# Freeing a weight ring's slots by quarters in a hybrid decoder block

## The diff under test

TensorE's last product on a group raises a new semaphore `w_spent` after its contraction tiles 1, 3 and 5, and SyncE waits for each quarter of the old group apart before it loads that quarter of the new one; the fourth quarter waits for the whole product, as before. Groups 18 and 19 and the first two are loaded as before. The last input product of a half now runs tile by tile over both of its outputs at once, so that its quarters are spent in turn. Three loads move ahead in the order of the steps: that of the gates' weights ahead of "IE", and those of the next half's first two groups ahead of the products "Q" and "Z".

```diff
-    s = [..., ("LA", p, 0), ("WD", g + 2)] + input_steps(p, PAST)
-    s += [("W", g + 2), ("WD", g + 3), ("W", g + 3), ("Q", p), ("WD", g + 4), ("W", g + 4), ("Z", p), ("WD", g + 5)]
+    s = [..., ("LA", p, 0), ("WD", g + 2)] + input_steps(p, PAST, [("WD", g + 3)])
+    s += [("W", g + 2), ("W", g + 3), ("WD", g + 4), ("Q", p), ("W", g + 4), ("WD", g + 5), ("Z", p)]
...
             def w_dma(n):
-                if n >= 2:
+                if n >= 18:
                     sp.wait_ge(*products_done(FREE_AFTER[n]))
                 for i in range(PIECES):
+                    if 2 <= n < 18:
+                        last = i == PIECES - 1
+                        sp.wait_ge(*(products_done(FREE_AFTER[n]) if last else (S["w_spent"], (PIECES - 1) * (n - 2) + i + 1)))
                     ks_ = slice(PIECE * i, PIECE * i + PIECE)
                     sp.dma_start(w_raw[slot(n)][:, ks_, :], w_all[n, :, ks_, :]).then_inc(w_landed[slot(n)][i], 16)
...
+            def spent(last, k):
+                if k % PIECE == PIECE - 1 and k < KT - 1:
+                    last.then_inc(S["w_spent"], 1)
...
                     last = nc.tensor.matmul(dst, a_lo, b_hi, start=False, stop=(k == KT - 1))
+                    if last_use:
+                        spent(last, k)
...              # the same in products, and in forgets for j == PAST and z == 1
-                if j == 0 and b == 0:
-                    last = products(dsts, ..., 4 * p + 1)
+                if j == 0 and b == 0 or j == PAST and b == 1:
+                    last = products(dsts, ..., 4 * p + 1 if j == 0 else None, j == PAST)
...              # last_use is set for the last product on each of groups 0 to 15
```

More of the change, by code:

```diff
@@ L62, in block_steps @@
     g = 4 * p
-    s = [("F", p, 0, PAST), ("S", p, PAST - 1), ("F", p, 1, PAST), ("LA", p, 0), ("WD", g + 2)] + input_steps(p, PAST)
-    s += [("W", g + 2), ("WD", g + 3), ("W", g + 3), ("Q", p), ("WD", g + 4), ("W", g + 4), ("Z", p), ("WD", g + 5)]
+    s = [("F", p, 0, PAST), ("S", p, PAST - 1), ("F", p, 1, PAST), ("LA", p, 0), ("WD", g + 2)] + input_steps(p, PAST, [("WD", g + 3)])
+    s += [("W", g + 2), ("W", g + 3), ("WD", g + 4), ("Q", p), ("W", g + 4), ("WD", g + 5), ("Z", p)]
     return s
@@ L256, in build @@
         names = """const_landed ident_ready fb_read lb_landed lb_step lb_ready w_hi_done w_ready sq_done rstd_done diag_done
-            rb_mm u_done xh_done xl_even_done xl_odd_done near_done f_mm f_read kd_ready kt_mm kt_hi kt_read i_mm i_hi_done i_read s_mm s_kept q_mm q_sig q_ready
+            rb_mm u_done w_spent xh_done xl_even_done xl_odd_done near_done f_mm f_read kd_ready kt_mm kt_hi kt_read i_mm i_hi_done i_read s_mm s_kept q_mm q_sig q_ready
             z_mm z_sig z_done lev_ready lev_mm lev_read  u_mm st_ready o_mm osq_done rs_done o_done tri_landed
@@ L496, in _, with product @@
         def _(pe):
-            def product(dst, lhs, rhs, new_group=None):
+            def spent(last, k):
+                if k % PIECE == PIECE - 1 and k < KT - 1:
+                    last.then_inc(S["w_spent"], 1)
+            def product(dst, lhs, rhs, new_group=None, last_use=False):
                 for k in range(KT):
@@ L505, in product, with products @@
                     last = nc.tensor.matmul(dst, a_lo, b_hi, start=False, stop=(k == KT - 1))
+                    if last_use:
+                        spent(last, k)
                 return last
-            def products(dsts, lhs, rhs, group):
+            def products(dsts, lhs, rhs, group, last_use=False):
                 for k in range(KT):
@@ L557, in forgets @@
                             last.then_inc(S["f_mm"], 1)
+                    if j == PAST and z == 1:
+                        spent(last, k)
             def turn_keys(p, z, j):
@@ L576, in inputs @@
                 dsts = [bank[2 + b][:, i * GC:i * GC + GC] for i in range(2)]
-                if j == 0 and b == 0:
-                    last = products(dsts, lambda i, k: state_tile(j, tiles[i], k), lambda i, k: w(k), 4 * p + 1)
+                if j == 0 and b == 0 or j == PAST and b == 1:
+                    last = products(dsts, lambda i, k: state_tile(j, tiles[i], k), lambda i, k: w(k), 4 * p + 1 if j == 0 else None, j == PAST)
                 else:
@@ L603, in queries @@
                 last = products([bank[2][:, z * HALF:z * HALF + HALF].rearrange("p (g a) -> p g a", g=2) for z in range(2)], lambda z, k: w[z](k),
-                                lambda z, k: own_block(k), 4 * p + 2)
+                                lambda z, k: own_block(k), 4 * p + 2, True)
                 last.then_inc(S["q_mm"], 1)
@@ L610, in gates @@
                 last = products([bank[3][:, qt * GC:qt * GC + GC] for qt in range(Q_TILES)], lambda qt, k: block_run((2 * qt + 1) * P, k),
-                                lambda qt, k: w(k), 4 * p + 3)
+                                lambda qt, k: w(k), 4 * p + 3, True)
                 last.then_inc(S["z_mm"], 1)
@@ L677, in values @@
                     for dst, t in zip(dsts, tiles):
-                        last = product(dst, lambda k: key_tile(t, k), w)
+                        last = product(dst, lambda k: key_tile(t, k), w, None, b == PAST + 2)
                 last.then_inc(S["v_mm"], 1)
@@ L699, in keys @@
                 else:
-                    last = product(bk[:, 0:HALF + NEAR], wk, lambda k: (bh[:, k, HALF:BLK], bl[:, k, HALF:BLK]))
+                    last = product(bk[:, 0:HALF + NEAR], wk, lambda k: (bh[:, k, HALF:BLK], bl[:, k, HALF:BLK]), None, z == 1)
                 if z == 1:
@@ L709, in at_queries @@
                     last = product(key_banks(n)[z][:, 0:HALF].rearrange("p (g a) -> p g a", g=2), w_of(group, slice(P * z, P * z + P)), own_block,
-                                   group if z == 0 else None)
+                                   group if z == 0 else None, z == 1)
                 last.then_inc(S["k_mm"], 1)
```

## The computation

```python
u = rms_norm(h, norm_w[layer])
proj = jnp.einsum('bsd,dc->bsc', u, w_in[layer])
hg_q, hg_f, hg_i, hg_z, at_q, at_k, at_v, at_z = jnp.split(proj, split_points, axis=-1)
o_hg = hgrn2_mixer(hg_q, hg_f, hg_i, lb)                 # then rms, gain, * silu(hg_z)
for window, dilation in ((128, 1), (512, 4), (2048, 16)):
    o_i, lse_i = dilated_window_attention(rope(at_q), rope(at_k), at_v, window, dilation)
...                                                      # mixed by softmax of lse, * silu(at_z)
h = h + jnp.einsum('bsc,cd->bsd', jnp.concatenate([o_hg, o_at], -1), w_out[layer])
return rms_norm(h, final_norm_w)
```

## The kernel as it stood

| | before |
|---|---|
| time, median of 3 runs | 562.24 us |
| the profiled execution's own time | 567.51 us |
| its span, slowest core (core 3) | 565.7 us |
| spans of the 8 cores | 549.3 to 565.7 us |
| mean granted TensorE clock, by core | 0.958 (core 3) to 0.981 |
| busy on core 3: TensorE matmul, VectorE, ScalarE, GpSimd | 513.2, 283.1, 195.6, 149.9 us |
| chain that ended last: PE / DMA / DVE | 80% / 6% / 6% |
| weight pieces: 80 loads of 256 KB, issue to landing | 5.5 us median |

### Profiler output for the unedited kernel

One profiled execution on the slowest core, in us unless ns is written; L12 is line 12 of the kernel. 1 busy time (PEld: TensorE's weight loads), 2 busy tenths in 40 slices (PEclk: granted clock), 3 DMA queues, 4 the chain that ended last, 5 costly groups with the idle time before them and its releaser, 6 DMA issues.

```text
span 565.7 us, 8790 instructions; the slowest of 8 cores (549.3 to 565.7 us)
## 1 busy us (share of the span) xinstructions
PE 513.2 (91%) x3596; PEld 481.5 (85%) x3596; DVE 283.1 (50%) x587; ACT 195.6 (35%) x364; POOL 149.9 (27%) x146
## 2 busy tenths in 40 slices
PE   0499899996989999999797999999989998999995
PEld 0389899996889888999797998997989997898895
DVE  0858775700494295410166472086534046877613
ACT  4375545511322111121321120032221247666541
POOL 1653030423530000103351022033320302323371
PEclk9999999999887998999897798999999999999998
DMA  8978270026300000002630022346546993200411
GB/s 225 324 236 262 68 231 1 1 75 147 107 26 2 0 1 2 1 0 75 187 94 0 1 75 75 131 128 198 175 148 173 246 234 131 74 2 1 122 66 74
DMA packets 29847, 58.31 MB, mean 103 GB/s; under 512 B 3184, under 2 KB 10992, under 8 KB 29552
## 3 DMA queue, kind: packets, MB, share of 16 engines
q1 hardware_dynamic: 29808, 57.76, 34.9%
HBM read 47.52 MB, written 6.55 MB: 96 GB/s over the span
## 4 chain that ended last, share of the span: by engine, by line
PE 80%; DMA 6%; DVE 6%; ACT 3%; POOL 2%; issue 1%; SPq 1%; DVEq 0%; POOLq 0%; ACTq 0%
PE bank L503 12%; PE bank L504 12%; PE bank L505 12%; PE bank L553 5%; PE bank L555 5%; PE bank L554 5%; DMA w_raw<-in_w_all 5%; PE bank L743 3%; PE bank L763 3%; PE bank L639 3%; PE bank L515 2%; PE bank L517 2%; PE bank L516 2%; DMA xtok<-in_x_tok 2%; PE bank L781 2%; PE bank L594 1%
## 5 line engine op out<-in xcount | busy, mean ns | idle before, releaser
L990 POOL TENSOR_TENSOR w_lo<-w_raw,w_hi 128x512 fp32r<-128x512 f32 x80 | 102.6, 1311 | 175.1 <-ACT w_hi L824 175.0
L824 ACT CAST w_hi<-w_raw 128x512 fp32r<-128x512 f32 x80 | 47.2, 620 | 72.3 <-DMA w_raw<-in_w_all 71.5
L503 PE MATMUL bank<-w_hi,xh 128*128 128x256 f32 x224 | 66.2, 296 | 3.0 <-DVE v_lo L1072 3.0
L504 PE MATMUL bank<-w_lo,xh 128*128 128x256 f32 x224 | 65.3, 292 | 0.0
L505 PE MATMUL bank<-w_hi,xl 128*128 128x256 f32 x224 | 65.2, 291 | 0.0
L503 PEld LDWEIGHTS bank<-w_hi,xh 128*128 128x128 f32 x224 | 45.1, 201 | 3.3 <-DVE v_lo L1072 3.2
L504 PEld LDWEIGHTS bank<-w_lo,xh 128*128 128x128 f32 x224 | 45.0, 201 | 0.0
L505 PEld LDWEIGHTS bank<-w_hi,xl 128*128 128x128 f32 x224 | 45.0, 201 | 0.0
L553 PE MATMUL bank<-xh,w_hi 128*128 128x512 f32 x96 | 39.8, 415 | 2.9 <-POOL xl L990 2.9
L503 PE MATMUL bank<-w_hi,bh 128*128 128x256 f32 (+1 forms) x144 | 42.1, 292 | 0.0
L504 PE MATMUL bank<-w_lo,bh 128*128 128x256 f32 (+1 forms) x144 | 41.8, 290 | 0.0
(11 more groups left out here) (217 smaller groups left out, 1413.2 us busy)
## 6 DMA issues: line engine op xcount, KB each, us to landing
w_raw<-in_w_all SPq DMA_DIRECT2D x80, 256.0 KB, 5.5
xtok<-in_x_tok SPq DMA_DIRECT2D x16, 512.0 KB, 8.8
x_raw<-in_x_cols SPq DMA_DIRECT2D x12, 512.0 KB, 10.9
ks<-keys SPq DMA_DIRECT2D x16, 336.0 KB, 11.2
keys<-turned SPq DMA_DIRECT2D x8, 512.0 KB, 4.2
b_raw<-in_x_cols SPq DMA_DIRECT2D x2, 1024.0 KB, 13.3
qd<-turned SPq DMA_DIRECT2D x16, 128.0 KB, 3.8
tab<-in_rope SPq DMA_DIRECT2D x1, 1344.0 KB, 6.5
```

What stands on the lines that cost most here:

```text
L503: nc.tensor.matmul(dst, a_hi, b_hi, start=(k == 0), stop=False)
L504: nc.tensor.matmul(dst, a_hi, b_lo, start=False, stop=False)
L824: nc.scalar.copy(w_hi[slot(n)][:, ks_, :], w_raw[slot(n)][:, ks_, :]).then_inc(S["w_hi_done"], 1)
L990: return nc.gpsimd.tensor_tensor(dst, a, b, op)
```

## Expected

TensorE, busy for 91% of the span, was taken to bound the kernel. Waits of 14.5 us plus clock of 7.5 us made 22.0 us; less 5 us, this gave 545 us, 17 us less, range 537 to 553 us.

## Timing with the edit

Change in run time: -1.5%.

The changed kernel takes 554.7 us (median of 4 runs, 553.17 to 555.24) against 563.3 us before (four runs): a ratio of 0.985, 95% interval 0.980 to 0.990. That is 8.6 us less, half of the forecast 17 us, and just above the range of 537 to 553 us. Some executions of any of these kernels show cores of one die at a lower granted clock (down to 0.92 and less) and can take over 10 us longer; the ratios leave them out.

What follows compares the result with a forecast made beforehand.

Steps and rivals of the forecast that it cites:

- The forecast's 22 us: On the slowest core: 14.5 us of TensorE's waits for weights plus 7.5 us of lost clock, 22.0 us to gain.
- All five waits for weights go: TensorE's five waits for the low part of a new group vanish as reloads start earlier: 14.5 us.
- That GpSimd is not short there: At the first half's two waits for weights, bandwidth and GpSimd are not short; the reload starts too late. No size.
- With no idle stretch ahead TensorE keeps the full clock: Behind the four larger waits for weights, the clock stays full instead of falling to 0.50 to 0.66: 7.5 us.
- 5 us come off: Deduction by judgement: other cores wait less, and VectorE's level chain after the second wait holds TensorE: 5 us.
- The signals cost nothing: The signals cost nothing visible; the quarters are issued singly, off the path.
- the moved steps take the small transfers from the front of the loads: Two small transfers no longer precede the reloads, so a landing of 6.53 us fits under the next product.
- The way to the other side: Early pieces crowd the queues, delaying small transfers of inputs and gates; TensorE waits, clock falls: 568 us; slower 0.03.

## Looking back

### Why the prediction was too high

**The main cause.** The change did remove the waits for weights, but the time fell only from 563.3 to 554.7 us, for two reasons. The forecast's 22 us were read on the one core that lost most; the mean core had 16.6 us to gain, 10.6 of waits and 6.0 of clock. And VectorE's chain on the recurrence's levels became the wait that ends last and took about 6.3 us of these back: once TensorE ran ahead, it stood at the level products, TensorE's products on what that chain prepares, up to 2.6 us at a time, once in each half, 3.9 us a core, and lost 2.4 us a core more of clock away from the weights (10.7 to 13.1). About 10 us are left by this sum; the mean span of the eight cores fell by 9.1 us (556.0 to 546.9). That the chain is the cause was shown by moving two parts of it ahead, the first into time in which VectorE was idle (6.2 and 4.2 us on core 1): the changed kernel then took 544.5 us, its waits at the level products were gone, and its mean span was 7.3 us shorter, 3.9 us of it these waits and 2.2 us clock. The kernel before gains nothing from the same move (563.0 us, ratio 0.998).

**All five waits for weights go, 14.5 us.** The mechanism held: 11.2 us a core became 0.6. This term and the next were mis-sized, since both were read from core 3, the slowest core of an execution of 567.5 us, whose span stood 9.7 us above the mean of the eight; in 25 other executions of that kernel the slowest core stood 5.5 us above (median). Together they were 16.6 us on the mean core and not 22.0. That core did fall by 15.5 us (565.7 to 550.2), but the time is that of whichever core is slowest, and the slowest after the change, core 1, had fallen by only 8.8 us (562.1 to 553.3). That GpSimd is not short there does not fit the rows of the two stretches of the first half, in which GpSimd was busy for 6.00 of 6.00 and 3.00 of 3.00 us; the waits went all the same, and at most 0.5 us of waiting for weights is left there on any core.

**With no idle stretch ahead TensorE keeps the full clock, 7.5 us.** As a net gain this step failed. The clock is full where it was low behind the weights (1.00 at the same four times on core 3), 6.0 us on the mean core, but span x (1 - clock) fell by only 3.5 us a core, 16.6 to 13.1. After the change the granted clock was 0.66 over 10 us and 0.61 over 13 us behind the two new waits on core 1, and 0.57 over 8 us among level products ahead of which TensorE had not waited at all. These products, many of 32 columns, are often followed by a low clock without a wait of their own: in the kernel before after 24 of 32 sets (four on each core), and after 29 of 32 in the kernel without any of these waits, which keeps 9.8 us a core of that loss. Where it came behind one of the two new waits it lasted longer, 6.8 to 13.7 us against 3.4 to 6.8 us after the same sets before. Both levels, 1.2 and 2.4 GHz, are as the Trainium skill has them (TensorE: Matmul & The Clock Gate, Part 1: The HAM clock gate), and the 0.50 over 6 us before and the 1.00 after on core 3 agree.

**5 us come off: other cores wait less, and VectorE's long chain will hold TensorE at the next step, so part of one wait returns.** This term was too small: the first of its two reasons was worth 5.4 us (22.0 less 16.6) and the second 6.3 us, 11.7 us together. VectorE's chain was named, but only for the first half. From the gates on it runs there for 16.7 to 18.1 us after the change (16.5 to 17.8 before), and TensorE without its waits needs about 17 (5.6 for the next forgets and 5.8 for each of two products on inputs). The second half was missed, and its cause is another: the weights that come earlier are split earlier on GpSimd, beside the end of the chain. VectorE's last four operations took 0.95 us together before and 5.3 us after on core 1, and six of the eight cores then waited 2.4 to 2.6 us. With that split held until the chain was done the four were short again, the wait was gone on every core, and the kernel took 550.3 us. The Trainium skill (SBUF — State Buffer, "SBUF: two separate sides") says that VectorE and GpSimd share a pair of ports, and that an operation of VectorE's on two inputs in SBUF, or in a mode that uses two ports, and one of GpSimd's hold it against each other for a whole instruction; the trace agrees, as VectorE's operations of 0.16 to 0.29 us took 1.23 to 1.39 us each, one for each of GpSimd's of 1.29 us. In the first half, too, GpSimd's split runs beside the chain, before and after the change (on core 1 five of its first operations took 7.0 us after and 2.4 before, three later ones 1.0 us after and 4.2 before); what holding that split would bring was not tested.

**The signals cost nothing; the moved steps take the small transfers from the front of the loads.** No wait shows a cost of the signals, though it was not measured apart. The moved steps were the greater half: with the loads moved ahead and each slot still freed as a whole the kernel took 558.8 us, with 4.4 us of waits for weights left a core. With slots freed by quarters and the loads in their old places it took 568.2 us, 0.7% slower than before: SyncE still stood at the transfer of inputs, 10.5 us of waits for weights stayed, and the second half's new wait of 2.5 us came on top.

**The way to the other side,** small transfers crowded out by the early pieces, is not what took the gain back: with the loads left as early as they were and only VectorE's order changed, the kernel fell to 543.8 us.

That was with the chain's first part alone ahead of its old place, 10.9 us less than with the change alone. Not all of this is gain that had been taken back: in the profiled executions the mean span is 9.8 us shorter (546.9 to 537.1), of which 2.4 us are waits at the level products and 2.6 us clock, but 3.5 us are a wait for attention values that stood in the kernel before as well. With both remedies, the chain's first part ahead and the split held, two runs took 539.8 and 540.3 us, 5 us below the forecast. In the mean span over all runs in the ratios the two together are worth 12.8 us (547.5 to 534.7), and each alone 8.6 and 4.5 us, so they nearly add up.

### What to carry to other kernels

When a transfer is made earlier, ask for each engine that handles the data where its work will now fall, and what runs beside it: here GpSimd's split moved next to VectorE's critical chain. Before a wait of the busiest engine is counted as gain, follow the chain that would end next at the same place, from its own start, and compare it with the time that the engine needs without the wait. Read what a change can give on the mean of the cores and not on the slowest core of one execution, which is an extreme. Finer signals bring nothing while the queue that must act on them stands at something else in its order.

### What the runs showed of the hardware

Beside GpSimd's subtractions of 128 x 512 elements (1.29 us each) the four VectorE operations, on two inputs in SBUF or copies, took 1.2 to 1.4 us whatever their size: one on 128 x 4 elements went from 0.16 to 1.23 us, one on 128 x 128 from 0.28 to 1.39 us.

The granted clock fell to 0.57 over 8 us on core 1 although TensorE counted as busy throughout: what it did before were products of 32 columns, eight in 1.06 us.
